# A four-layer transformer stack on one core: the first linear opened by halves of its k tiles, and modulation column sums folded through DRAM

### What is the reference?

```
cs = silu(c)
for i in range(DEPTH):
    ada = cs @ w_ada[i] + b_ada[i]                 # (1024) @ (1024 x 6144), and the like for mod_w_2, kv_mod_w_2
    sh1, sc1, g1, sh2, sc2, g2 = split(ada, 6)
    u = x * (1 + sc1) + sh1
    y = mixer(u)                                   # first one: u @ m_w_in, causal conv, gates, cell, @ m_w_out
    x = layer_norm(ALPHA * x + (1 + g1) * y)
    u = x * (1 + sc2) + sh2
    y = conv_ffn(u)
    x = layer_norm(ALPHA * x + (1 + g2) * y)
```

### Which lines change?

In the opening, the first two weight pieces hold 512 columns of four k tiles each instead of 256 columns of eight; TensorE runs the half with k tiles 0 to 3 ahead of the sums of blocks 1 and 3, and the other half after them. The load of x moves from ScalarE's queue to SyncE's, behind blocks 0 and 2; the third weight piece is loaded at once, the small parameter rows come behind all loads of m_qk, and ScalarE's gate-weight loads go behind its opening work. For the 48 later blocks, ada_acc is stored to a DRAM buffer and loaded back as four parts of 128 x 128, so that a partition holds 128 of the 512 columns; VectorE adds the four parts in two additions, and TensorE sums with one fp32 matmul against four columns that pick the partitions (pick). A block is taken one turn later than before, so the last of m1 moves from r_out to the turns ahead of r_r. The row work of the layer norm (dve_ln_rows) moves from the up-linear into the first turn of the down-linear, and the store and load of gate row f0 into the time after f0_up0.

```diff
             for q, (k0, nk) in enumerate(self.pieces):
                 cols, rows, width = self.at(i, q), self.r0 + k0 * P, 256 if self.kind == "f" else 512
+                if self.name == "m_qk" and i == 0:
+                    cols, rows, nk, width = self.at(0, 0), q * 4 * P, 4, 512
                 src = self.w[rows:rows + nk * P, cols:cols + width]
...
-                Linear("d_out", "t", a["d_w_out"][0], 2, wide(0), ada=blocks("m0", 11, 1))]
-        lin += [Linear("f1_up0", "f", up[1], 6, halves(0), ada=blocks("m1", 0, 6)),
+                Linear("d_out", "t", a["d_w_out"][0], 2, wide(0), ada=blocks("m0", 11, 1) + blocks("m1", 0, 1))]
+        lin += [Linear("f1_up0", "f", up[1], 6, halves(0), ada=blocks("m1", 1, 6)),
...
-                Linear("f1_up1", "f", up[1], 5, halves(6), ada=blocks("m1", 6, 5)),
+                Linear("f1_up1", "f", up[1], 5, halves(6), ada=blocks("m1", 7, 5)),
...
-        lin += [Linear("r_out", "t", a["rw_wo_2"][0], 2, wide(0), ada=blocks("m1", 11, 1))]
+        lin += [Linear("r_out", "t", a["rw_wo_2"][0], 2, wide(0))]
...
+        self.takes, summed = {}, None
         for x in lin:
             x.first, x.turn0 = at, turn
             at += x.turns * len(x.pieces)
             turn += x.turns
-            for i, b in enumerate(x.ada or ()):
-                self.ada_bank[b] = x.group(i)
+            for i, b in enumerate(x.ada):
+                if summed is not None:
+                    self.takes[x.name, i] = summed
+                summed = b
+        self.takes["r_r", 0] = summed
...
             self.sp_first(sp, b)
+        sp.dma_start(self.X[:], a["x"].rearrange("b (t p) d -> p (b t) d", p=P)).then_inc(*self.x_in.landed("x"))
         self.sp_weight(sp, 0)
         for b in (1, 3):
             self.sp_first(sp, b)
         self.sp_weight(sp, 1)
+        self.sp_weight(sp, 2)
+        self.sp_linear(sp, "m_qk")
         for name, dst, src, last in self.param_parts():
             if dst[0] > 0:
                 sp.dma_start(self.rows[dst[1]:dst[2], dst[0], :], src).then_inc(*self.params_in.landed(*(("rows",) if last else ())))
...
             early = min(per, 2)
             for w in range(L.first + i * per, L.first + i * per + early):
-                if w >= AHEAD:
+                if w >= SLOTS:
                     self.sp_weight(sp, w)
+                if name != "d_out" or w > L.first + i * per:
+                    self.sp_sum_in(sp)
             if i < len(L.ada):
                 self.sp_ada(sp, L.ada[i])
             for w in range(L.first + i * per + early, L.first + (i + 1) * per):
@@ -637,9 +652,51 @@
         for s in range(2):
             if b > len(self.ada_first):
                 sp.wait_ge(self.V, "ada used", b - 1, s)
+                if s:
+                    self.sp_sum_out(sp, b - 1)
             src = w[s * 512:(s + 1) * 512, :].rearrange("(k p) n -> p k n", p=P)
             dst = self.aring[:, s, :].rearrange("p (k n) -> p k n", k=4)
             sp.dma_start(dst, src).then_inc(*self.ada_in[s].landed(b))
+
+    def sp_sum_out(self, sp, b):
+        sp.wait_ge(self.V, "ada summed", b)
+        if b - 2 >= len(self.ada_first):
+            sp.wait_ge(self.fold_in, b - 2)
+        sp.dma_start(self.fold_rows[b % 2], self.aacc[:]).then_inc(*self.fold_out.landed(b))
+        self.stored_sum = b
+
+    def sp_sum_in(self, sp):
+        b = self.stored_sum
+        if b > self.loaded_sum:
+            tile, passed = self.sum_place(b)
+            sp.wait_ge(self.fold_out, b)
+            if passed:
+                sp.wait_ge(*passed)
+            if b > len(self.ada_first):
+                sp.wait_ge(self.T, "ada", b - 1)
+            src = self.fold_rows[b % 2].rearrange("a n -> (a n)").rearrange("(q p m) -> p q m", q=4, p=P)
+            sp.dma_start(tile.rearrange("p (q m) -> p q m", q=4), src).then_inc(*self.fold_in.landed(b))
+            self.loaded_sum = b
+
+    def sum_place(self, b):
+        name, i = next(k for k, x in self.takes.items() if x == b)
+        last = lambda name: (self.T, "used", self.lin[name].tile(self.lin[name].turns - 1, len(self.lin[name].pieces) - 1))
+        if name in ("m_qk", "m_v") or (name, i) == ("m_o", 0):
+            return self.m_o[:, 3, 512:D], (self.V, "first summed", 3)
+        if name in ("d_qk", "d_v"):
+            return self.d_o[:, 3, 512:D], last("f0_dn1")
+        if name == "r_r":
+            return self.r_k[:, 3, 512:D], last("f1_dn1")
+        return self.sum_top[:], (self.T, "gate sums", "m") if name[0] == "m" else (self.T, "used", self.lin["d_out"].tile(0, 0)) if name == "d_out" else None
+
+    def dve_sum(self, v, name, i):
+        if (name, i) in self.takes:
+            b = self.takes[name, i]
+            parts = self.sum_place(b)[0].rearrange("p (q m) -> p q m", q=4)
+            v.wait_ge(self.fold_in, b)
+            v.tensor_tensor(parts[:, 0:2, :], parts[:, 0:2, :], parts[:, 2:4, :], ALU.add).then_inc(*self.V.up())
+            v.wait_ge(self.V)
+            v.tensor_tensor(parts[:, 0, :], parts[:, 0, :], parts[:, 1, :], ALU.add).then_inc(*self.V.up("folded", b))
...
-    def pe_ada(self, pe, b):
-        bank = self.ada_bank.get(b, 7)
-        pe.wait_ge(self.V, "ada summed", b)
-        if bank in self.free:
-            pe.wait_ge(*self.free[bank])
-        for j in range(4):
-            m = pe.matmul(self.bank[bank][:, j:j + 1], self.aacc[:, j * P:(j + 1) * P], self.ones[:, 0:1], True, True)
-        m.then_inc(*self.T.up("ada", b))
-        self.free[bank] = (self.V, "mod", b)
-
-    def dve_ada_take(self, v, b):
-        _, bias, at, _ = self.ada_blocks[b]
-        v.wait_ge(self.T, "ada", b)
-        v.tensor_tensor(self.mod[:, at:at + 4], self.bank[self.ada_bank.get(b, 7)][:, 0:4], bias, ALU.add).then_inc(
-            *self.V.up("mod", b))
+    def pe_ada(self, pe, name, i):
+        if (name, i) in self.takes:
+            b, bank = self.takes[name, i], self.lin[name].group(i)
+            pe.wait_ge(self.V, "folded", b)
+            if bank in self.free:
+                pe.wait_ge(*self.free[bank])
+            pe.matmul(self.bank[bank][:, 0:4], self.sum_place(b)[0][:, 0:P], self.pick, True, True).then_inc(*self.T.up("ada", b))
+            self.free[bank] = (self.V, "mod", b)
+
+    def dve_ada_take(self, v, name, i):
+        if (name, i) in self.takes:
+            b, bank = self.takes[name, i], self.lin[name].group(i)
+            _, bias, at, _ = self.ada_blocks[b]
+            v.wait_ge(self.T, "ada", b)
+            v.tensor_tensor(self.mod[:, at:at + 4], self.bank[bank][:, 0:4], bias, ALU.add).then_inc(*self.V.up("mod", b))
 
     def dve_ada(self, v, b):
         cs = self.ada_blocks[b][3]
@@ -782,13 +837,12 @@
             for t in range(4):
                 col = cs[:, 4 * s + t:4 * s + t + 1]
                 src = self.aring[:, s, t * 512:(t + 1) * 512]
+                v.wait_ge(self.V)
                 if s == t == 0:
-                    v.wait_ge(self.V)
                     if b > len(self.ada_first):
-                        v.wait_ge(self.T, "ada", b - 1)
+                        v.wait_ge(self.fold_out, b - 1)
                     v.tensor_scalar(self.aacc[:], src, col, None, ALU.mult).then_inc(*self.V.up())
                 else:
-                    v.wait_ge(self.V)
                     v.scalar_tensor_tensor(self.aacc[:], src, col, self.aacc[:], ALU.mult, ALU.add).then_inc(*self.V.up())
             self.V.mark("ada used", b, s)
         self.V.mark("ada summed", b)
...
-    def dve_residual(self, v, name, st, gates, alpha, lnst=None, follow=None):
+    def dve_residual(self, v, name, st, gates, alpha, lnst=None, follow=None, rows=None):
         L = self.lin[name]
         v.wait_ge(self.gates_in, st)
         for i in range(L.turns):
             self.dve_ahead_all(v, name, i)
+            self.dve_sum(v, name, i)
+            if rows and i == 0:
+                for t in range(TT):
+                    rows(t)
...
     def act_first(self, a):
         self.act_loads(a)
         a.wait_ge(self.V, "params", 0)
         a.activation(self.cs[:, 0:8], self.cols["c"], ACT.Silu).then_inc(*self.A.up())
         a.activation(self.cs[:, 8:16], self.cols["c_2"], ACT.Silu).then_inc(*self.A.up("silu"))
-        self.act_m_loads(a)
         scale, shift = self.plain_modulation(0)
         for h in range(2):
             a.wait_ge(self.V, "first", h)
             a.wait_ge(self.V, "first", 2 + h)
-            if h:
+            self.act_turn(a, "m u", scale, shift, range(4 * h, 4 * h + 2))
+            if h == 0:
                 self.act_split(a, 0)
-            self.act_turn(a, "m u", scale, shift, range(4 * h, 4 * h + 4))
-        self.act_split(a, 1)
+            self.act_turn(a, "m u", scale, shift, range(4 * h + 2, 4 * h + 4))
+            if h == 0:
+                self.act_split(a, 1)
+        self.act_m_loads(a)
 
     def pe_first(self, pe):
         pe.wait_ge(self.core_in, "core")
@@ -1091,11 +1150,35 @@
```

(117 more changed lines are left out.)

### What does the profiler show before the change?

How to read it: one execution, slowest core, us unless ns; L and a number is a source line. 1 busy time by engine, 2 the same in 40 slices (tenths; PEclk the granted TensorE clock), 3 DMA queues, 4 the chain that set the end, 5 groups by cost and what they waited for, 6 DMA issues and landing times.

```text
span 3166.0 us, 46111 instructions
## 1 busy us (share of the span) xinstructions
PE 3006.9 (95%) x19763; PEld 2441.4 (77%) x19788; DVE 1982.2 (63%) x3051; ACT 1091.1 (34%) x1667; POOL 97.6 (3%) x116
## 2 busy tenths in 40 slices
PE   6999999999988999998999999999999998899999
PEld 5877788887866888884877778778887777778887
DVE  5856897787468896787455677654444255554353
ACT  2334432233146432233333333342224344542122
POOL 0000000000000000000002222000000001000000
PEclk8999999999999999998999999999999999999999
DMA  7751554545530454542210000233322220032232
GB/s 230 192 160 54 181 179 163 183 160 173 189 105 21 157 196 146 200 163 65 95 49 11 13 13 10 103 89 104 93 93 95 83 91 27 8 107 93 94 106 80
DMA packets 236545, 346.09 MB, mean 109 GB/s; under 512 B 19621, under 2 KB 121965, under 8 KB 236341
## 3 DMA queue, kind: packets, MB, share of 16 engines
q1 hardware_dynamic: 221236, 329.63, 32.3%
q10 hardware_dynamic: 15104, 13.52, 1.4%
HBM read 340.97 MB, written 2.15 MB: 108 GB/s over the span
## 4 chain that ended last, share of the span: by engine, by line
PE 80%; DVE 11%; ACT 4%; DMA 3%; issue 1%; SPq 0%; DVEq 0%; ACTq 0%
PE bank L141 79%; DVE w_tiles L150 2%; PE bank L144 1%; DVE w_low L150 1%; DMA first_ada<-in_w_ada 1%; ACT w_high L147 1%; DMA weight_ring<-in_d_w_in 1%; DVE ada_acc L162 1%; DVE w_g L150 1%; ACT w_tiles L147 1%; DVE x_natural L162 1%; ACT stage L147 1%; ACT L147 0%; DVE x_sm L168 0%; DVE x_natural L150 0%
## 5 line engine op out<-in xcount | busy, mean ns | idle before, releaser
L150 DVE TENSOR_TENSOR w_low<-weight_ring,w_high 128x2048 fp32r<-128x2048 f32 (+2 forms) x212 | 463.7, 2187 | 455.0 <-ACT w_high L147 454.8
L147 ACT ACTIVATE w_high<-weight_ring 128x2048 fp32r<-128x2048 f32 (+2 forms) x212 | 388.1, 1831 | 610.4 <-DMA weight_ring<-in_mlp_down 179.2
L141 PE MATMUL bank<-u_high,w_high 128*128 128x512 f32 x1472 | 577.3, 392 | 12.0 <-DVE w_low L150 6.2
L141 PE MATMUL bank<-u_high,w_low 128*128 128x512 f32 x1472 | 573.8, 390 | 0.0
L141 PE MATMUL bank<-u_low,w_high 128*128 128x512 f32 x1472 | 573.8, 390 | 0.0
L141 PE MATMUL bank<-w_high,u_high 128*128 128x512 f32 x896 | 353.1, 394 | 7.2 <-DVE w_low L150 2.5
L141 PE MATMUL bank<-w_low,u_high 128*128 128x512 f32 x896 | 350.9, 392 | 0.0
L141 PE MATMUL bank<-w_high,u_low 128*128 128x512 f32 x896 | 350.6, 391 | 0.0
L141 PEld LDWEIGHTS bank<-u_high,w_high 128*128 128x128 f32 x1472 | 276.9, 188 | 70.3 <-ACT stage L147 7.0
L141 PEld LDWEIGHTS bank<-u_high,w_low 128*128 128x128 f32 x1472 | 276.9, 188 | 58.3
L141 PEld LDWEIGHTS bank<-u_low,w_high 128*128 128x128 f32 x1472 | 277.0, 188 | 56.7
(11 more groups left out here) (411 smaller groups left out, 4398.9 us busy)
## 6 DMA issues: line engine op xcount, KB each, us to landing
ada_ring<-in_mod_w SPq DMA_DIRECT2D x48, 1024.0 KB, 7.6
weight_ring<-in_f_w_up SPq DMA_DIRECT2D x44, 1024.0 KB, 5.1
ada_ring<-in_w_ada SPq DMA_DIRECT2D x40, 1024.0 KB, 7.3
weight_ring<-in_mlp_up SPq DMA_DIRECT2D x32, 1024.0 KB, 5.5
weight_ring<-in_mlp_down SPq DMA_DIRECT2D x32, 1024.0 KB, 5.0
weight_ring<-in_f_w_down SPq DMA_DIRECT2D x24, 768.0 KB, 4.6
weight_ring<-in_m_w_in SPq DMA_DIRECT2D x16, 1024.0 KB, 10.4
weight_ring<-in_d_w_in SPq DMA_DIRECT2D x12, 1024.0 KB, 5.2
```

The costliest lines, as they stand in the source:

```text
L141: return self.e.matmul(out, l, r, start=start, stop=stop, skip_group_check=True)
L147: return self.e.activation(out, in_, f, **kw) if self.live else QUIET
L150: return self.e.tensor_tensor(out, a, b, op) if self.live else QUIET
```

### What were the times without the change?

| | before |
|---|---|
| median of the runs | 3153.66 us |
| profiled execution | 3167.36 us, span 3166.0 us |
| mean granted TensorE clock | 0.982 |
| PE busy | 3006.9 us (95%) |
| DVE busy | 1982.2 us (63%) |
| ACT busy | 1091.1 us (34%) |
| matmul share of the chain that ended last | PE 80%, DVE 11%, ACT 4%, DMA 3% |

### What was expected?

The prediction took TensorE as the bound where the change acts, provided VectorE's splits stay ahead. From 3153.7 us it took 29 for folds and 12 for the opening and added 1 for waits: 3114 us, range 3098 to 3134.

### Did it help?

The kernel now needs 0.65% more time.

| | before | after |
|---|---|---|
| median of five runs each | 3153.66 us (3151.05 to 3163.89) | 3178.14 us (3175.68 to 3182.85) |
| span of the profiled execution | 3166.0 us | 3174.3 us |
| mean granted clock | 0.982 | 0.978 |
| PE busy | 3006.9 us | 2987.6 us |
| DVE busy | 1982.2 us | 2011.9 us |

The change made the kernel slower: ratio of the times 1.0065, 95% interval 1.0047 to 1.0082, which is 20 us (15 to 26); the two medians lie 24 us apart. TensorE is busy 19 us less and VectorE 30 us more, where the forecast had 29 us less for the folds and 34 us more; and yet the time went up. TensorE must wait more.

What follows compares the result with a forecast made beforehand.

Steps and rivals of the forecast that it cites:

- A block's sum gets 0.6 us cheaper on TensorE, 29 us in 48 blocks: At each later block's sum on TensorE: 0.9 us before, an estimated 0.3 us after; 29 us saved over 48 blocks.
- VectorE's two additions cost 0.7 us, in slack almost everywhere: On VectorE: two added additions take about 0.7 us a block, 34 us in all, in slack almost everywhere.
- The trip through DRAM hides in a turn: Store and load of the folded parts: the trip has most of a turn, about 22 us, to hide in.
- The slower outcome that the forecast named, 3187 us: Late fold loads delay VectorE's splits, 1.3 us in each of 48 turns, no opening gain: 3187 us; slower given 0.06.
- The opening saves 12 us: First turn: 48 of 96 matmuls run in TensorE's early gap; it ends near 67.5 instead of 80.17, saving about 12 us.
- New waits +5 us, waits for block sums that fall away -4 us: First dn0 turn waits for the f0 gate row and VectorE gets more work: +5 us; block-sum waits fall away: -4 us.

### Why the forecast went wrong: the work shrank, the waits grew

**The main cause.** With folded sums, TensorE's sum of a block comes after two additions of VectorE, and in the turns whose sums ScalarE evicts (m_v, m_o, d_v, r_r) the program put them behind VectorE's last low split. That split needs ScalarE's high split, which ScalarE makes only after it has evicted the turn's last sum. So TensorE, which asks for the block's sum right at the turn's end, stood idle for a whole chain of 0.60 (eviction) + 1.8 (high split) + 2.3 (low split) + 0.7 us (additions), 5.47 us with the gaps, at 166, 201, 232 and 1539 us. At 888 us it stood idle for 5.65 us, as VectorE first ended its work on ada_acc and then made the split and the additions. Before, the sum read ada_acc itself (in m_v it was ready at 172.1 us, 3 us before the turn's end), and these waits came to 6.9 us in all. With the additions moved one instruction ahead, everything else left as it was, the ratio to the kernel before went from 1.0065 to 0.9968: 30 us, more than the whole slowdown of 20 us by the ratio. The waits account for about 20 us of that (30.2 to 10.2 us). The other 10 us no run divides. The clock is a part of them where the waits were: between 130 and 240 us the granted clock was 0.91 (part of the stretch at the 1.2 GHz level) and 0.98 with the additions early. Over the whole of the two profiled executions it was 0.978 in both, and these lie 24 us apart; over all runs its median was 0.976, and 0.979 with the additions early.

**Step by step.**

- *A block's sum gets 0.6 us cheaper on TensorE, 29 us in 48 blocks.* Right for one sum, and a little low: 0.9 us became 0.22, and turns without a wait are 0.7 us shorter, which would be 33 us in 48 blocks. But it is a gain only where TensorE does not wait. With the additions and the gate row in better places the kernel is at 0.9938 of the time before (0.9919 to 0.9957), and with the opening alone at 0.9961 (0.9944 to 0.9977): a difference of 7 us, which the intervals do not separate from nothing (with the row work put back as well it is 0.9940, 0.9924 to 0.9956). In the kernel with both placements mended TensorE still waits 21 us ahead of block sums, against 4 us with the opening alone.
- *VectorE's two additions cost 0.7 us, in slack almost everywhere.* The size is right (0.74 us for the pair). "In slack almost everywhere" was the failed step. It rested on VectorE's busy share alone (63 of 75 us): the pair was late in four turns where VectorE stood idle for 6 to 16 us just ahead of the split in front of it. The place in the stream decided, and not the share.
- *The trip through DRAM hides in a turn.* Right. At the first loss the parts landed at 149.7 us and were added at 165.5. The slower outcome that the forecast named, 3187 us, had the load come late and hold up the splits, and no gain in the opening. In fact the split came late and held up the additions, and the opening did gain; that 3187 lies near the measured 3178 us is luck.
- *The opening saves 12 us.* Right: 0.9961 of the time before with the opening alone, 12 us (7 to 18). The first turn's products start at 32.9 us instead of 56.0. On the way the forecast was too late by 4 us: the second half began at 51.2 us instead of about 55, and the turn ended at 63.7 instead of 67.5, 16.5 us earlier than before, of which 14 us were left from 137 us on.
- *New waits +5 us, waits for block sums that fall away -4 us.* Here the failed step shows in the sum. The second term has the wrong sign: these waits grew from 6.9 to 30.2 us, and with the two in the down-linears to 39.8. The first named a right cause, the gate row, and was too small: with only the row's store and load moved ahead of f0_up0, on top of the early additions, the ratio went from 0.9968 to 0.9938, 9 us.

**The account.** Each step is a kernel that ran, as a ratio to the kernel before: opening alone 0.9961 (-12 us); with the folds, the additions early and the gate row early 0.9938 (-7 us more, not clear of the noise); gate row late 0.9968 (+9, at the edge of it); additions behind the split 1.0065 (+31, clear of it). Together about +20 us.

On the order of VectorE's stream the Trainium skill, page "Perfetto Trace Analysis", section "Tensor Engine Instruction (MATMUL, LD_WEIGHTS)", says: "ACT/DVE/GPSIMD are strict FIFO". The trace agrees: the additions, with their data in SBUF for 16 us, started at 165.54, right when the split of 163.33 ended.

On the gate row the page "DMA: Bandwidth & Descriptors" of the Trainium skill, section "Rules for kernel authors", says of a strided last dimension: "Lowers to one descriptor per element". The trace agrees: between 517 and 530 us ScalarE's DMA queue moved 1040 packets, for a store of 1024 elements. This store of 4 KB, issued at 517.6 us, landed 11.4 us later, while the median for the folds' 48 stores of 256 KB was 5.8 us.

What the folds are worth once both placements are mended stays open. The last turn with a block's sum is over by 1550 us, and the weight load that before started at 1572 us starts 23.8 us earlier with the opening alone and 19.6 us earlier with the folds on top; the kernel with the folds comes out ahead only in the stretch after that, up to the load that before started at 2004 us, and no block is summed in that stretch. So the traces show no gain of the folds over the turns that have them, where 33 us were to be had. Part of it goes into waits: 2.7 us at 90 us, 4.1 at 215, 4.8 at 860, and 3.4 and 6.0 in the down-linears. With the layer norm's row work back in the up-linears the last two went, but 8.8 us of waits for the additions came in the up-linears; the other three no run took away. Another part goes with the clock where f0_up0 begins: from 340 to 385 us the granted clock is 0.85 in the kernel with both placements mended, 0.96 with the opening alone and 1.00 before, and some 5 us of lead are lost there. What brings the lower clock on was not tried.

### What carries over to other kernels?

When an operation on the bound engine is made cheaper by handing part of it to another engine, look at where the new part stands in that engine's stream, and follow each instruction ahead of it to what it waits for: an engine that is a third idle still delivers late when the new work stands behind an instruction that waits for the end of the same turn. Place it right after the last thing that it needs. And price a DRAM round trip by the place where its issuer and its reader block, not by its bytes: 4 KB stored element by element held two engines for 12 us. Last, when a change has several parts, set each against a kernel that has only the others: the opening's 12 us stand by themselves here, and the folds' 7 us do not.

### What did the runs show of the hardware that was not expected?

- The clock can fall behind an idle gap and not in it: in the kernel after, TensorE stood idle for 2.24 us up to 32.88 us, its next four products came 0.23 to 0.33 us apart (granted clock 1.00, the 2.4 GHz level), and only from 33.9 to 37.3 us did they come 0.43 us apart (granted clock 0.50, the 1.2 GHz level). In the longer gap from 160.9 to 166.3 us it fell inside the gap: 1.00 up to 163.6 us, 0.50 from there on.
- Idle gaps of 5.5 us in a busy stream can cost more than their length: behind the first the products came 0.43 us apart (from 166.78 us on, granted clock 0.50 up to 170.4) instead of 0.23, and the four turns with such a gap lost 5.2 to 8.1 us.
- Stores of 256 KB from ada_acc took from 2.4 to 12.7 us to land, median 5.8 us; the waits named above are for none of them.
